# Two transformer blocks on one core: the last head group's DMA order, one ScalarE step's place, and the tiling of the GLA level products

## The edit

On the DMA queue, the reads of the last group's crossing are issued before the transfers of `v_far` and before the second gate slab instead of behind them; the broadcast of the gate bias is issued behind the fourth gate slab instead of the third. On ScalarE, at chunk 10, `heads_gained(2)` stands before the chunk's evacuation instead of behind it. On TensorE, every level but level 0 is made of tiles of 32 key rows: levels of blocks over 32 tokens stream the late half of the block, those of blocks of 32 tokens and fewer stream only the late halves of the blocks within 32 tokens (16 columns, strided), and the diagonal streams 32.

```diff
             load(M_GATE)
+            move_heads(2, 2)
             sp.wait_ge(s.acc_free0, (C_ATT + 8) // 2 + 1)
             for b in range(2):
                 sp.dma_start(av[64 * (1 - b):64 * (2 - b), 1 + b], v_far[64 * b:64 * (b + 1)]).then_inc(s.v_far_in, 16)
             load(M_GATE + 1)
-            move_heads(2, 2)
             load(M_GATE + 2)
+            load(M_GATE + 3)
             sp.dma_start(gate_bias, w.gate_bias_row.rearrange("(o c) -> o c", o=1).to_broadcast([P, 2 * D])).then_inc(s.bias_in, 16)
-            for m in range(M_GATE + 3, M_FF2):
+            for m in range(M_GATE + 4, M_FF2):
                 load(m)
...
                     else:
+                        b = 2 if t > LEVELS else 2 << (LEVELS - t)
                         for a in range(TT):
-                            at, half = (hd % 2 * 2 + a) * P, P // 2
-                            if t == 1:
-                                ins = nc.tensor.matmul(bank[0:half, first + hd // 2, at + half:at + P],
-                                                       k_[:, hd, a * P:a * P + half], q_[:, hd, a * P + half:(a + 1) * P],
-                                                       start=True, stop=True)
-                                continue
-                            side = half if t == 2 else P // 4
-                            for e in range(P // side):
-                                c = a * P + e * side
-                                ins = nc.tensor.matmul(bank[e * side:(e + 1) * side, first + hd // 2,
-                                                            at + e * side:at + (e + 1) * side],
-                                                       k_[:, hd, c:c + side], q_[:, hd, c:c + side],
-                                                       start=True, stop=True)
+                            at = (hd % 2 * 2 + a) * P
+                            for r in range(0, P, 32):
+                                if r % b >= max(b // 2, 32):
+                                    continue
+                                base = r // b * b if b > 32 else r
+                                cols = slice(base + b // 2, base + b) if b > 32 else slice(r, r + 32)
+                                dst = bank[r:r + 32, first + hd // 2, at + cols.start:at + cols.stop]
+                                late = q_[:, hd, a * P + cols.start:a * P + cols.stop]
+                                if b <= 32 and t <= LEVELS:
+                                    dst, late = [v.rearrange("p (n t) -> p n t", t=b)[:, :, b // 2:b] for v in (dst, late)]
+                                ins = nc.tensor.matmul(dst, k_[:, hd, a * P + r:a * P + r + 32], late, start=True, stop=True)
...
                 if t >= 3 * AG:
+                    if t == 10:
+                        heads_gained(2)
                     at = 512 * (t - 3 * AG)
                     evacuate(silu_r[:, :, at:at + 512], pair(C_ATT + t), C_ATT + t, n + 4, ACT.Silu, rms=8)
...
-                if t in (5, 8, 10):
-                    heads_gained((5, 8, 10).index(t))
+                if t in (5, 8):
+                    heads_gained((5, 8).index(t))
```

## The computation

```python
ATTN_GROUPS = ((128, 1), (512, 4), (2048, 16))   # 3 groups of 8 heads of width 64
def second_block(x, ...):
    h = rms_norm_2(x, norm1_g)
    p_attn, p_q, p_k, p_v, p_r, p_a, p_gate = split(h @ w_in)
    o_attn = dilated_attention(q, k, v, attn_q_norm_g, attn_k_norm_g)   # q, k RMS-normed per head
    log_a = log_sigmoid(p_a @ gla_gate_up + gla_gate_bias) / 16
    o_gla = gated_linear_attention(p_q, p_k, p_v, log_a)                # 4 heads
    o_gla = rms_norm_2(o_gla, gla_out_norm_g) * silu(p_r)
    gates = sigmoid(p_gate + branch_gate_bias)
    x = x + (gates[0] * (o_attn @ w_attn_branch) + gates[1] * (o_gla @ w_gla_branch)) @ w_out
    h2 = rms_norm_2(x, norm2_g)
    return x + square(relu(h2 @ w_ff_up)) @ w_ff_down
# GLA: o_t = sum over s <= t of (q_t . k_s . exp(sum of log_a from s+1 to t)) v_s
```

## The kernel as it stood

| | |
|---|---|
| time, median of 3 runs | 791.64 us (789.64 to 792.92) |
| the profiled execution's own time | 791.89 us |
| its span in the profile | 789.8 us |
| TensorE busy | 780.4 us (99%) |
| VectorE busy | 589.7 us (75%) |
| ScalarE busy | 466.3 us (59%) |
| DMA | 149.79 MB, mean 190 GB/s |

### Profiler output for the unedited kernel

How to read it: one execution, slowest core, us unless ns; L and a number is a source line. 1 busy time by engine, 2 the same in 40 slices (tenths; PEclk the granted TensorE clock), 3 DMA queues, 4 the chain that set the end, 5 groups by cost and what they waited for, 6 DMA issues and landing times.

```text
span 789.8 us, 12463 instructions
## 1 busy us (share of the span) xinstructions
PE 780.4 (99%) x4828; PEld 660.3 (84%) x4828; DVE 589.7 (75%) x926; ACT 466.3 (59%) x673; POOL 20.5 (3%) x52
## 2 busy tenths in 40 slices
PE   9999999999999999999999997999999999999998
PEld 7888889888888888888888876888888888888886
DVE  6996789987878788678888774677775765556654
ACT  6876556655656666987557445656644654434542
POOL 0000000000000000000211200010000000000000
PEclk9999999999999999999999998999999999999999
DMA  9863344665655563737394889323656555665551
GB/s 327 286 255 107 108 160 161 214 208 165 204 186 195 198 231 114 247 125 242 130 283 153 263 241 333 109 85 130 216 177 193 171 189 177 210 202 178 181 183 53
DMA packets 89549, 149.79 MB, mean 190 GB/s; under 512 B 4192, under 2 KB 48032, under 8 KB 89248
## 3 DMA queue, kind: packets, MB, share of 16 engines
q1 hardware_dynamic: 88784, 148.11, 57.0%
q10 hardware_dynamic: 720, 1.05, 0.4%
HBM read 144.44 MB, written 4.19 MB: 188 GB/s over the span
## 4 chain that ended last, share of the span: by engine, by line
PE 90%; DVE 4%; DMA 3%; ACT 1%; POOL 1%; issue 1%; SPq 0%; ACTq 0%; DVEq 0%
PE bank L567 19%; PE bank L568 18%; PE bank L569 18%; PE bank L656 15%; PE bank L661 8%; PE bank L404 3%; DMA raw<-in_w_in 3%; PE bank L1067 2%; DVE w_lo L1917 1%; PE bank L1069 1%; PE bank L640 1%; PE bank L1193 1%; PE bank L1221 1%; DMA arena<-in_x_turned 1%; DVE arena L2436 1%
## 5 line engine op out<-in xcount | busy, mean ns | idle before, releaser
L1917 DVE TENSOR_TENSOR w_lo<-raw,w_hi 128x1024 fp32r<-128x1024 f32 (+1 forms) x254 | 302.8, 1215 | 56.2 <-ACT w_hi L1363 55.0
L1363 ACT CAST w_hi<-raw 128x1024 fp32r<-128x1024 f32 (+1 forms) x254 | 259.0, 1046 | 126.7 <-PE bank L569 92.9
L567 PE MATMUL bank<-w_hi,h_both 128*128 128x512 f32 x352 | 141.2, 401 | 0.3 <-DVE w_lo L1917 0.2
L568 PE MATMUL bank<-w_lo,h_both 128*128 128x512 f32 x352 | 137.9, 392 | 0.0
L569 PE MATMUL bank<-w_hi,h_both 128*128 128x512 f32 x352 | 137.8, 391 | 0.0
L567 PE MATMUL bank<-w_hi,a_both 128*128 128x512 f32 (+1 forms) x318 | 124.3, 391 | 0.0
L568 PE MATMUL bank<-w_lo,a_both 128*128 128x512 f32 (+1 forms) x318 | 123.5, 388 | 0.0
L569 PE MATMUL bank<-w_hi,a_both 128*128 128x512 f32 (+1 forms) x318 | 123.4, 388 | 0.0
L656 PE MATMUL bank<-a_both,w_hi 128*128 128x512 f32 x512 | 121.5, 389 | 0.0
L656 PEld LDWEIGHTS bank<-a_both,w_hi 128*128 128x128 f32 x512 | 95.5, 188 | 19.4
L567 PEld LDWEIGHTS bank<-w_hi,h_both 128*128 128x128 f32 x352 | 66.5, 189 | 15.7 <-issue 2.2
(11 more groups left out here) (241 smaller groups left out, 888.5 us busy)
## 6 DMA issues: line engine op xcount, KB each, us to landing
raw<-in_w_in SPq DMA_DIRECT2D x45, 1024.0 KB, 5.4
raw<-in_w_up SPq DMA_DIRECT2D x22, 1024.0 KB, 5.1
raw<-in_w_ff_up SPq DMA_DIRECT2D x16, 1024.0 KB, 5.5
raw<-in_w_ff_down SPq DMA_DIRECT2D x16, 1024.0 KB, 4.9
raw<-in_w_down SPq DMA_DIRECT2D x11, 1024.0 KB, 4.9
raw<-in_w_out SPq DMA_DIRECT2D x8, 1024.0 KB, 5.1
raw<-in_w_gla_branch SPq DMA_DIRECT2D x4, 1024.0 KB, 5.0
heads_crossing<-arena SPq DMA_DIRECT2D x12, 256.0 KB, 4.3
```

Source lines behind the costliest of these rows:

```text
L567: nc.tensor.matmul(dst, l_hi, r_hi, start=start, stop=False)
L568: nc.tensor.matmul(dst, l_hi, r_lo, start=False, stop=False)
L1363: nc.scalar.copy(dst, raw_half(m % RAW, half, size, cols)).then_inc(s.hi_done, 1)
L1917: nc.vector.tensor_tensor(dst, raw_half(n // 2 % RAW, n % 2, size, cols), h, ALU.subtract).then_inc(s.lo_done, 1)
```

## A guess before measuring

The prediction took TensorE to bound the kernel almost everywhere; -1.6 us from the levels and +0.5 from the slab's landing made about -1.1 us, so 790.5 us, between 786.0 and 794.5.

## On the chip

Run time stayed within half a per cent, up by 0.37%.

| | before | after |
|---|---|---|
| time, median | 790.05 us (7 runs, with those shown ahead) | 793.52 us (7 runs, 793.04 to 795.39) |
| ratio after to before | | 1.0037, 95% interval 1.0021 to 1.0052 |
| span of the profiled execution | 789.8 us | 791.9 us |
| first score product | 487.50 us | 489.32 us |
| wait of TensorE before it | 4.04 us | 6.02 us |

What follows compares the result with a forecast made beforehand.

Steps and rivals of the forecast that it cites:

- What bounds the place: Before the first score product: TensorE's one long wait, 4.04 us, ended by the second gate slab's landing through ScalarE's steps.
- the slip of the slab's landing: Second gate slab on the DMA queue: lands about 0 to 2 us later than before, likeliest +0.5 us.
- the gain of the levels: TensorE's level products: smaller tiles save 2.2 us of TensorE, counted as -1.6 us of the time.
- the same bytes have to pass before it lands: DMA ahead of the second gate slab: unchanged bytes keep its landing within about 0 to 2 us of the old one.
- The later issue: Second gate slab on the DMA queue: issued some 4 us later, behind the crossing's reads and their wait for its writes.
- the way to slower: Second gate slab: its landing slips by the whole 4 us and the wait passes it on, 795.6 us; slower had 0.11.
- half of three levels: TensorE: three of five levels (1.15 us) come late and the wait may swallow their gain; half of it was counted.
- The new order of ScalarE's two steps brings nothing by itself: ScalarE between the slab's landing and the scores: the swapped steps keep their sum, so no gain by themselves.

## Review

### Why the prediction was wrong

The main cause of the slowdown is the place of the crossing's reads in the DMA queue. They wait for the crossing's writes to land, and ahead of `v_far` and of the second gate slab that wait holds both: the slab is issued at 472.81 us instead of 469.60 and lands at 483.0 instead of 481.2. ScalarE splits that slab before it scales the heads, evacuates the last gate chunk and copies GLA's output, and the first score products wait for these; they begin at 489.32 us instead of 487.50. With that one move alone on the kernel before, the time rose by 0.45% (0.31 to 0.58%), as much as by the whole change (0.37%); with the slab put back ahead of the reads in the changed kernel, the time was 0.9978 of before.

- What bounds the place was read rightly: TensorE's one long wait, ended by the slab's landing through ScalarE's order. With the split moved behind the copies in the changed kernel, the wait fell from 6.02 to 0.82 us and the time to 0.9936 of before.
- Two terms of the forecast's sum failed: the slip of the slab's landing (+0.5 us) and the gain of the levels (-1.6 us). The reason given for the first, that "the same bytes have to pass before it lands", was wrong: +0.5 us where 1.8 was measured, near the upper end of the 0 to 2 us that the prediction allowed. The later issue was forecast well (some 4 us, 3.21 measured). But the bytes were not the same: from 464 us to the landing the DMA engines moved about 4.5 MB before and 5.2 MB after, as busy in one as in the other (share 1.00 and 0.99). Under the old order the reads landed behind the slab: where only ScalarE's step was moved, the slab's split began at 480.92 us and the reads came at 483.93. Under the new order the reads' 1 MB is done by 478.3 us and the slab is last. Of the later issue only 1.39 us came back by a faster transfer. With the reads moved alone none came back (11.50 us against 11.59), and the landing slipped by 3.6 us; that is close to the way to slower that the prediction named, the whole slip of the issue (its 795.6 us for it leaves out the levels' gain that the sum counts, and lies above its own range).
- The levels were forecast to give 2.2 us of TensorE, 1.6 of it in the time. They gave 0.5 us of TensorE and nothing of the time that can be told: with the tiles alone it was 0.9994 of before (0.9980 to 1.0008), an interval that could hide 0.5 us (0.06%) but only just 1.6 (0.20%). This is the larger of the two misses, and it decided the direction that was forecast. Two errors. The 34 ns taken for a record of 32x32 is that of the 64-token level, and the 58 ns taken for one of 64x64 that of the 128-token level; the records of both are 64 columns wide (form 128*64 in the profile), so their difference holds no price of streamed columns. The 32-column records of the small levels already followed one another at 9.8 ns, and half the columns made that 9.6. And what TensorE gains ahead of a wait that another engine ends goes into that wait; the prediction granted that to half of three levels, and it holds for all. Of 0.46 us gained behind the last level, all but 0.17 was gone at 458.20 us, where TensorE waited 0.40 us for VectorE's low part; the rest lengthened the wait before the scores, which begins 0.16 us earlier.
- "The new order of ScalarE's two steps brings nothing by itself" holds where the reads are early: from the start of the slab's split to the first scores it is 6.29 us in the changed kernel, and as much with the reads moved alone and ScalarE's steps in the order of before. Under the old queue order it costs: moved alone, it made the time 1.0019 of before (1.0005 to 1.0032), by a wait of 1.01 us for reads that the evacuation used to cover.
- The sum that the traces show: +1.82 us at the first scores, then +0.23 us because one more of the products behind them ran at the lower clock, 0.43 us where the later ones take 0.23 (from the first to the second group of scores 6.98 us against 6.75), 2.05 us in all (0.26%) and within the interval of the measured 0.21 to 0.52%. Forecast was -1.6 + 0.5. The 0.8 us up to the measured 2.9 lie in executions that were not profiled: the profiled one of the kernel before took 791.89 us, 1.0 us above the mean of its seven runs, that of the changed kernel 0.2 us above its mean.

What stays open: no run put the reads ahead of the slab without their wait, so how much of the slip is the wait's and how much the reads' own bytes is not shown. The slab took from 10.2 to 11.6 us to land in the runs that issued it at about 473 us, and why it was fast in the profile of the changed kernel and slow where the reads alone were moved (there the fourth gate slab is not ahead of the bias broadcast) was not tried. The parts do not add up to the whole: the reads alone and ScalarE's step alone cost 0.45% and 0.19%, the whole change 0.37%: early reads take away the wait that the step makes, and what is left of the difference is within the intervals.

### What to carry to other kernels

In a queue that issues in order, a transfer that waits for a semaphore delays everything behind it (here two transfers by some 3 us), so put it behind whatever can already go, unless the wait is over. Before moving a transfer forward, look at what its consumer is doing when it lands: here the last of the reads came 5.8 us earlier (478.3 us against 484.1) to an engine that was waiting for the very slab they had displaced; with the slab issued ahead of them the same kernel took 789.34 us, with the split of the slab moved behind the steps that did not need it 786.40 us. And work saved on the busiest engine can be lost at the next wait that another engine ends: of 0.46 us of TensorE saved here, 0.16 was left where the long wait begins, and that wait took the rest.

### What the runs showed of the hardware

Products in different column positions of TensorE ran side by side: records of 64 streamed columns came every 64 ns in the level that uses one 64-column position (16 in 1.03 us), every 31 ns in the one that uses two (32 in 0.98 us), and records of 32x32 in four positions every 9.8 ns. Halving the streamed columns from 32 to 16, strided, changed 9.8 to 9.6 ns. The Trainium skill states in "TensorEngine Tiling (Array Packing)", section "Instruction Overhead", that a product of one streamed column takes as long as one of 60; the trace agrees in that 16 columns were hardly faster than 32, and no run here has fewer.

The granted clock fell also after a shorter wait. With the slab issued ahead of the reads TensorE waited 2.24 us, and the windows (columns as in the section on the result) show half the clock, 1.2 of 2.4 GHz, behind it:

```profile
486.00:488.00 2.00, 2.00 (x23) 1.69 (x16) 1.04 (x4) 1.23 (x2) 0.00 (x0) 0.50 1.07 432
```

With the split behind the copies and a wait of 0.82 us it stayed up:

```profile
486.00:488.00 2.00, 2.00 (x10) 1.60 (x10) 2.00 (x3) 1.69 (x2) 0.00 (x0) 1.00 1.08 414
```

Whether the length of the wait alone settles this is not shown. In the runs of the kernel before that stood beside the experiments, the mean granted clock of an execution, over the whole of it, was between 0.995 and 1.000: the eight of 44 at 0.999 or above took 788.0 to 789.3 us, the eighteen at 0.996 or below 791.0 to 793.9, and none of the changed kernel's seven was above 0.996. None of those eight was profiled, so what TensorE did in them is not shown.
